# Recurrence steps placed inside the groups of products, and eight instead of four feature tiles of the output projection done block by block

## The diff under test

The list gets entries `("part", item, kt)`: the group is begun and stopped ahead of product kt, the steps of a slot are put there, and the group goes on behind them. A slot stands where its share of the unit's projection time is reached, ahead of or inside a group, and no longer behind the group; ScalarE and VectorE pass over a "part". In the output projection tiles 0 to 7 go tile by tile and 8 to 15 block by block (0 to 11 and 12 to 15 before), and the column sum and the norm of a finished block come four tiles earlier in the next block.

```diff
@@ all_items
         for i, item in enumerate(dense):
+            if k and i in groups and i != groups[0]:
+                span = group_time(R, item)
+                while done < len(slots) and (done * total / len(slots) < past + span or i == groups[-1]):
+                    kt = int((done * total / len(slots) - past) / span * 8) * 2
+                    if slots[done]:
+                        if 0 < kt < 16:
+                            out.append(("part", item, kt))
+                        out += slots[done]
+                    done += 1
+                past += span
             out.append(item)
-            if k and i in groups:
-                past += group_time(R, item) if i != groups[0] else 0.0
-                upto = len(slots) if i == groups[-1] else int(past / total * len(slots))
-                for s in slots[done:upto]:
-                    out += s
-                done = upto
@@ column_order
-    return [(nt, b) for nt in range(12) for b in range(R.nb)] + [(nt, b) for b in range(R.nb) for nt in range(12, 16)]
+    return [(nt, b) for nt in range(8) for b in range(R.nb)] + [(nt, b) for b in range(R.nb) for nt in range(8, 16)]
@@ tables, and the loops over column_order of TensorE and ScalarE
-        if nt == 13 and b:
+        if nt == 9 and b:
@@ tensor
-            def features(key, wv, c0, m, h):
+            begun = {}
+            def features(key, wv, c0, m, h, upto=KT):
                 n = h.shape[2]
                 o = begin(key)[0:m, 0:n]
-                for kt in range(KT):
+                for kt in range(begun.get(key, 0), upto):
                     ins = pe.matmul(o, lhsT=wv[:, kt, c0:c0 + m], rhs=h[:, kt, :], start=kt == 0, stop=kt == KT - 1)
-                ins.then_inc(gemm_done, 1)
+                begun[key] = upto
+                if upto == KT:
+                    ins.then_inc(gemm_done, 1)
...
+                elif kind == "part":
+                    group(it[1], it[2])
@@ vector
-                if b == 0 or x >= 12 * NB:
+                if b == 0 or x >= 8 * NB:
                     w.wait_ge(x1_in[nt // 4], 64)
...
-                if nt == 14 and b:
+                if nt == 10 and b:
                     norm_columns(b - 1, C_NFFN, HT, b, h2_ready)
```

More of the change, by code:

```diff
@@ L629, in transposes, with tokens @@
                     ins.then_inc(gemm_done, 1)
-            def tokens(it):
+            def tokens(it, upto=KT):
                 t0, t1 = TT[it[2]]
@@ L638, in tokens @@
                 h = hx(t0, t1)
-                for kt in range(KT):
+                for kt in range(begun.get(it, 0), upto):
                     ins = pe.matmul(o, lhsT=h[:, kt, :], rhs=wv[:, kt, :], start=kt == 0, stop=kt == KT - 1)
-                ins.then_inc(gemm_done, 1)
+                begun[it] = upto
+                if upto == KT:
+                    ins.then_inc(gemm_done, 1)
             def o_bank_free(k, i):
@@ L760, in step, with group @@
                     ins.then_inc(os_done, 1)
+            def group(it, upto=KT):
+                kind = it[0]
+                if kind == "V":
+                    tokens(it, upto)
+                elif kind in ("K", "Q"):
+                    k, b, dt = it[1:]
+                    span = TB[b] if kind == "K" else TQ[b]
+                    if k == 0:
+                        normed(*span)
+                    if UNITS[k][0]:
+                        wv = slab((kind, k), 4096).rearrange("p (k n) -> p k n", k=KT)
+                        features(it, wv, dt * 128, 128, hx(*span), upto)
+                    else:
+                        wv = slab(("QK", k), 4096).rearrange("p (k n) -> p k n", k=KT)
+                        features(it, wv, 0 if kind == "Q" else 128, 128, hx(*span), upto)
+                elif kind == "G":
+                    wv = slab(("G", it[1]), 4096).rearrange("p (k n) -> p k n", k=KT)
+                    features(it, wv, it[3] * 128, 128, hx(*TQ[it[2]]), upto)
+                else:
+                    ma = slab(("MA", it[1]), 4096).rearrange("p (k n) -> p k n", k=KT)
+                    features(it, ma, 0 if it[3] == "ga" else 128, 128, HT[:, :, FB[it[2]][0]:FB[it[2]][1]], upto)
             w.wait_ge(consts_ready, 1)
@@ L769, in tensor @@
                     features(it, slab(("GD",), 256).rearrange("p (k n) -> p k n", k=KT), 0, 16, hx(*TB[it[1]]))
[L770 to L788, removed]
+                elif kind in ("V", "K", "Q", "G", "M"):
+                    group(it)
+                elif kind == "part":
+                    group(it[1], it[2])
                 elif kind == "E":
@@ L1059, in scalar @@
                         ins.then_inc(e_ready, 1)
-                elif kind not in ("N", "K", "Q", "EC"):
+                elif kind not in ("N", "K", "Q", "EC", "part"):
                     step(it)
@@ L1362, in vector @@
                         dve.memset(EQ[h % 2][:, 1024:T_OWN], 128.0 ** -0.5).then_inc(e_ones, 1)
-                elif kind not in ("V", "G", "M", "E", "GD"):
+                elif kind not in ("V", "G", "M", "E", "GD", "part"):
                     step(it)
```

## The computation

```python
h = rmsnorm(x, norm_mix)                         # 2048 features
q, k, v, g, gates = split(h @ w_in)              # one projection, 11280 columns
# per head, branch A (GLA, 4 heads) and branch B (RetNet, 4 heads), in chunks:
o = (q * decay) @ S + tril(q @ k.T * decay) @ v
S = decay_chunk * S + (k * decay).T @ v
y_a = (norm(o_a) * silu(g_a)) @ w_gla_up
y_b = (norm(o_b) * silu(g_b)) @ w_ret_up
m = sigmoid(gate_a) * y_a + sigmoid(gate_b) * y_b
x = x + m @ w_out                                # the output projection
h2 = rmsnorm(x, norm_ffn)
x = x + (silu(h2 @ w_gate) * (h2 @ w_up)) @ w_down
return rmsnorm(x, norm_final), S                 # prompt: 4 x 2048 tokens; samples: 128 x 1, own S
```

## Where the time went without the edit

| | before |
|---|---|
| median of 3 runs | 2209.63 us |
| the profiled execution's own time | 2211.9 us |
| its span, slowest core (core 3) | 2210.3 us |
| spans of all cores | 2204.8 to 2210.3 us |
| mean granted clock, even / odd cores | 0.976 to 0.977 / 0.988 to 0.992 |
| PE busy | 2067.9 us, 94% |
| DVE busy | 638.5 us, 29% |
| ACT busy | 472.9 us, 21% |

### Its profile

The page is one execution under the profiler, slowest core; times in us unless marked ns, Lnnn a source line. Parts: engine busy times, 40 slices in busy tenths (PEclk is TensorE's granted clock), DMA queues, the critical chain, the costliest instruction groups (busy, mean ns, idle before and its releaser), DMA issues.

```text
span 2210.3 us, 29584 instructions; the slowest of 8 cores (2204.8 to 2210.3 us)
## 1 busy us (share of the span) xinstructions
PE 2067.9 (94%) x11274; PEld 1080.2 (49%) x11274; DVE 638.5 (29%) x1169; ACT 472.9 (21%) x1001; POOL 81.8 (4%) x156
## 2 busy tenths in 40 slices
PE   2999999998888889999999899999999999999997
PEld 2647565564654644444444344444444444444445
DVE  3743443533322313221213520121002100210047
ACT  2423233242442524011111210000000000000045
POOL 0000000000000000000000000000000000000000
PEclk9999999999999999999999999999999999999998
DMA  7532413222222222455464413444434442443354
GB/s 196 195 61 56 80 22 63 39 44 44 39 42 41 40 51 47 93 112 109 88 153 80 76 39 77 72 91 77 77 55 88 94 77 46 79 82 77 57 101 153
DMA packets 34433, 171.85 MB, mean 78 GB/s; under 512 B 3296, under 2 KB 10224, under 8 KB 20336
## 3 DMA queue, kind: packets, MB, share of 16 engines
q0 software_dynamic: 21488, 132.21, 33.3%
q1 hardware_dynamic: 12800, 37.67, 5.0%
HBM read 292.11 MB, written 9.96 MB: 137 GB/s over the span
## 4 chain that ended last, share of the span: by engine, by line
PE 88%; DVE 4%; issue 3%; ACT 3%; DMA 2%; DVEq 0%; ACTq 0%; POOLq 0%; SPq 0%; POOL 0%
PE ps L617 54%; PE ps L825 18%; PE ps L640 8%; PE ps L812 5%; DMA arena<-w_rec 1%; ACT arena L946 1%; DVE arena L1143 1%; DMA arena<-xo 1%; DVE arena L1153 1%; PE ps L688 0%; PE ps L737 0%; PE ps L739 0%; PE ps L628 0%; DVE arena L1406 0%; DVE arena L1346 0%
## 5 line engine op out<-in xcount | busy, mean ns | idle before, releaser
L617 PE MATMUL ps<-arena 128*128 128x512 bf16 x5568 | 1226.6, 380 | 8.8 <-DVE arena L1406 8.8
L617 PEld LDWEIGHTS ps<-arena 128*128 128x128 bf16 x5568 | 542.5, 98 | 646.7 <-issue 15.1
L825 PE MATMUL ps<-arena 128*128 128x512 bf16 (+3 forms) x2096 | 417.8, 362 | 6.6 <-DVE arena L1426 4.6
L825 PEld LDWEIGHTS ps<-arena 128*128 128x128 bf16 x2096 | 203.4, 98 | 221.8 <-issue 12.3
L640 PE MATMUL ps<-arena 128*128 128x256 bf16 x2048 | 250.0, 278 | 1.0 <-ACT arena L1030 1.0
L1117 ACT ACTIVATE arena<-ps 128x512 f32<-128x512 f32 x88 | 52.5, 597 | 772.1 <-PE ps L617 772.1
L640 PEld LDWEIGHTS ps<-arena 128*128 128x128 bf16 x2048 | 201.1, 100 | 30.0 <-issue 2.2
L1426 DVE TENSOR_TENSOR arena<-arena,ps 128x512 bf16<-128x512 f32 x88 | 60.4, 687 | 536.3 <-PE ps L617 536.3
L1388 DVE TENSOR_TENSOR arena<-arena,ps 128x512 f32<-128x512 f32 (+3 forms) x176 | 112.3, 638 | 263.4 <-PE ps L825 263.4
L812 PE MATMUL ps<-arena 128*128 128x512 bf16 x512 | 114.6, 379 | 1.1 <-DVE arena L1248 1.1
L1380 DVE TENSOR_TENSOR arena<-ps,arena 128x512 f32<-128x512 f32 x64 | 44.3, 691 | 208.4 <-PE ps L812 204.7
(11 more groups left out here) (96 smaller groups left out, 921.5 us busy)
## 6 DMA issues: line engine op xcount, KB each, us to landing
arena<-w_rec POOLq DMA_DIRECT2D x28, 1024.0 KB, 9.2
arena<-w_fd POOLq DMA_DIRECT2D x32, 704.0 KB, 6.9
arena<-w_fg POOLq DMA_DIRECT2D x20, 1024.0 KB, 7.5
arena<-w_fu POOLq DMA_DIRECT2D x20, 1024.0 KB, 9.2
arena<-w_ma POOLq DMA_DIRECT2D x16, 1024.0 KB, 8.7
arena<-xo SPq DMA_DIRECT2D x8, 1024.0 KB, 13.7
arena<-xp SPq DMA_DIRECT2D x8, 1024.0 KB, 6.0
arena<-w_mu POOLq DMA_DIRECT2D x16, 512.0 KB, 8.8
```

Source lines behind the costliest of these rows:

```text
L617: ins = pe.matmul(o, lhsT=wv[:, kt, c0:c0 + m], rhs=h[:, kt, :], start=kt == 0, stop=kt == KT - 1)
L825: ins = pe.matmul(o, lhsT=wv[:, kt, (nt % 2) * 128:(nt % 2) * 128 + 128], rhs=MT[:, kt, t0:t1], start=kt == 0, stop=kt == nk - 1)
```

## A guess before measuring

TensorE, busy for 94% of the span, was taken as the limit, so its standing still counts: 2209.6 - 45 (recurrence steps) - 9 (output projection) = 2156 us on odd cores; even cores set 2158 us, range 2132 to 2188.

## Measured

New time over old: 0.9737, so faster.

The changed kernel takes 2152.05 us (median of 4 runs) against 2210.43 us before, a ratio of 0.9737 (95% interval 0.9718 to 0.9756): 2.6% faster.

What follows compares the result with a forecast made beforehand.

Steps and rivals of the forecast that it cites:

- The first step: Recurrence steps on odd cores: spread inside projection groups, they lose four fifths of 56.0 us of TensorE waits, 45 us.
- four fifths: Share of the 56.0 us of TensorE waits at odd cores' recurrence steps expected to go, 45 us.
- not bunching but queues: Recurrence waits are ScalarE and VectorE queues; even cores keep nearly all, kernel ends at 2200 us; within 2% 0.33.
- The second step: Output projection, odd cores: six groups, 21 us, cover the 16 us norm, so the feed-forward's 8.8 us wait goes.
- The third step: Even cores' recurrence steps: half of 96.6 us of waits goes, 48 us; they end near 2158 us and set it.
- need their time in any order: Even cores' sample steps hang on VectorE's updates, whose time order cannot change, so only half the waits, 48 us, go.

## Looking back

### Why the prediction came out at the right time, and where it was wrong

**The main cause.** In the kernel before, TensorE met the steps of the recurrence in bunches behind a group of products, and stood still at them, since VectorE and ScalarE, which go through the same list in order, had not yet made their inputs or emptied their bank. Placing the steps one by one inside the groups took the waits on an odd core from 61.6 to 27.5 us. This part alone gave 2165.23 us (45 us less), the whole change 2152.05 us. Of the 34.1 us, 29 fell away from 485 us on (475 us after), where the keys and queries of the head that is projected beside the steps are not rotated (45.6 to 16.5 us), and only 5 ahead of that (16.0 to 11.0 us).

**The first step, waits at the steps on the odd cores: right in sum, too narrow in mechanism.** The prediction said that four fifths of 56.0 us would go, 45 us, because a step would no longer stand right behind the one that its input comes from. The stretch with the recurrence became 45.6 us shorter. But only 34.1 of 61.6 us of waits at the steps went, and 2.1 us at other places; 9.4 us came as less busy time for the same matmuls, a term that the sum did not have. Part of it is plain: a matmul of 512 columns is listed with 379 ns, and they start 216 ns apart (sixteen in 3.62 us), so each time that TensorE stops, some 0.16 us more lie open that otherwise overlap. 32 waits fewer (64 to 32 at these steps) make, by estimate, 5.1 us of that; the rest of the 9.4 us wasn't traced to a cause. The profile models where a matmul ends, so the split into waits and busy time is the model's, and the 45.6 us are not. The Trainium skill, "TensorE: Matmul & The Clock Gate", sections "Single matmul latency" and "Back-to-back issue gap", gives (398 + N) / 2.4 ns for one matmul and N / 2.4 + 2.5 ns from one to the next, by estimate 379 and 216 ns at 512 columns; this case's 379 and 216 ns agree. The second section also puts a sustained stream of 512 columns at about 131 ns each; here sixteen in 3.62 us are 216 ns each, and the measurement decides.

So the sum was met in part by luck: a share that was 11 us too high was made up by two terms that were left out. The step that failed is the share. "Four fifths" held roughly for the waits behind the key copies ("o" 17.6 us to 0, "kvp" 17.7 to 8.9), but not for "kt", the largest of the rows, which went from 26.3 to 18.6 us. The distance was too large as well: steps 1.2 us of products apart, as the prediction had it, follow from 46 half groups over 68 slots, which the list has for the first three heads only; for the other five it has 34 or 38, some 0.9 us.

What "kt" waited for was in part another thing than a step that had just been handed over. In the kernel before all 26.3 us lie from 489 us on. A common one (six times), VectorE and then TensorE on core 5:

```profile
591.73 0.69 DVE L1209 TENSOR_TENSOR arena<-ps,arena 128x512 bf16<-128x512 f32 x1 [2.79 <-PE ps L617]
592.34 0.47 DVE L1286 SCALAR_TENSOR_TENSOR arena<-arena,ps 128x256 f32<-128x256 f32 x1
592.73 0.48 DVE L1143 TENSOR_SCALAR arena<-ps,arena 128x256 bf16<-128x256 f32 x1
```

```profile
593.35 0.22 PE L696 MATMUL ps<-arena 128*128 128x128 bf16 x1 [1.62 <-DVE arena L1143]
```

From the group's end at 591.6 us VectorE empties that group, then updates the state (for which it needs the step "kv", handed over at 591.46 us), then frees the bank that "kt" wants. So the emptying of the group and the bunch both have a share in it. Such waits are gone with spreading: from 475 us on 10.4 of the 26.3 us are left, of them 6.6 us in three waits of 2.2 us, where VectorE and ScalarE first make the decay table of the next head. But 8.2 us came anew, in twelve waits of 0.6 to 0.8 us ahead of 475 us, where "kt" had not waited: there VectorE's rotation of a group, 2.6 us, now stands ahead of the step that frees the bank. Moving all steps, in bunches, through the group showed how much the place matters: ahead of the group "kt" waited 3.40 us at nine places and the kernel took 2271.4 us; at the middle 1.67 us and 2187.73 us; near the end the kernel took 2186.8 us, no better. The rival that the prediction named ("not bunching but queues") is thus half of the truth: the waits stood in VectorE's and ScalarE's queues, and spreading shortened them. On the odd cores (means) the runs divide the gain so: 12 us for the projection (2206.6 to 2194.8 us), 11 us for bunches moved from behind the groups to their middle (to 2183.4 us), and 35 us for spreading (to 2148.8 us), the largest part.

**The second step, the norm of the first block: right, but for a small term.** 8.8 us of TensorE's wait ahead of the feed-forward were to go because six groups of 3.5 us cover the 16 us of the norm. The wait is gone, also with the projection changed alone, and the stage is 9.7 us shorter (11.4 us when changed alone). The prediction missed a small term: after the 8.8 us of standing still the clock was granted at 0.61 in the next 6.4 us, and the first 64 products of the feed-forward took 16.43 us, then 13.98 us: 2.4 us came back on top. In the whole change 1.7 us of it were lost again to a lower clock at the start of the projection (0.84 over 10.4 us).

The kernel before, core 5, over the 6.4 us behind the wait:

```profile
1265.60:1272.00 6.40, 6.38 (x19) 2.37 (x20) 1.66 (x3) 0.86 (x2) 0.00 (x0) 0.61 0.00 0
```

**The third step, the even cores: wrong.** The prediction counted on half of 96.6 us, 48 us, and said that the even cores would end near 2158 us and set the time. They ended at 2115.7 to 2120.5 us, 87 us earlier than before, and the odd cores set the time. The idle time ahead of the three steps that it counted (sample updates, the transposes of the normed chunk, "kt") fell by 56 us (96.6 to 40.6), and the whole stretch with the recurrence became 77.2 us shorter. The views of core 0, before and after, from 80 us to the first up-projection:

```profile
80.00:819.90 739.90, 613.36 (x4493) 428.00 (x4492) 380.43 (x1015) 433.19 (x1046) 17.50 (x33) 0.96 0.65 179
```

```profile
80.00:742.70 662.70, 597.50 (x4499) 419.13 (x4497) 383.06 (x1016) 439.80 (x1051) 16.97 (x32) 0.98 0.72 199
```

PE stands still 61.3 us less (126.5 to 65.2 us) and is busy 15.9 us less with the same products, at a granted clock of 0.98 instead of 0.96.

The argument that the sample updates "need their time in any order" failed: the wait for them fell from 41.5 to 17.9 us. Their work is the same; presumably TensorE no longer asks for the next update while the last still waits its turn, but no run takes this apart. How much of the 15.9 us is clock and how much is ends of matmuls that nothing overlaps was not taken apart.

**Why the time was hit all the same.** The odd cores' own sum in the prediction was 2156 us, from 45 and 9 us; measured were 45.6 and 9.7 us, the first with the luck told above. The error on the even cores, some 39 us, was of no account as it went the safe way: that is luck too.

### What to carry to other kernels

When an engine that sets the time runs a side chain between its groups, look up for each wait what the releasing engine did in the time ahead: here it was often not the chain's own work alone but also the emptying of the group that had just ended. Steps handed over singly, at even distances and inside the groups, cost nothing visible to split and were worth 35 us over bunches in the middle of the groups; bunches moved by one group, from behind it to ahead of it, made the kernel slower by 70 us (2201.79 to 2271.4 us, both with the new projection), so a placement rule is tried at more than one offset. And when a program has two kinds of cores, a part's worth is read on the kind that ends last: the new projection gave 8 us alone and 13 us behind the other part, and the bunches ahead of the groups made the even cores 19 us faster and the odd ones 72 us slower.

### What the hardware showed that was not expected

With all steps ahead of the groups, TensorE on core 5 waited 3.4 us at nine places. Behind six of them it ran on at a lower granted clock (0.54 to 0.78 over 6.3 us; at worst sixteen products in 6.49 instead of 3.62 us), behind three the clock stayed at 1.00. It fell to 0.73 behind two waits of 2.4 and 2.5 us and stayed at 1.00 behind another of 2.5 us. After waits of 1.67 us, with the steps at the middle, the next sixteen took 3.62 us. So a wait's length alone does not tell whether slow products follow; here they came to about 15 us at eight places, on top of 113 us of waits. The Trainium skill, "TensorE: Matmul & The Clock Gate", section "What's actually happening", tells of a half-rate state after idleness; this trace agrees where the clock fell (0.54 after 3.4 us of standing still), and at three of the nine places it did not fall.

Splitting an accumulation of sixteen products to let other matmuls write other banks cost nothing visible: sixteen whole take 3.62 us, and the parts of one with steps between them run at the same 0.216 us each. On the changed kernel, core 5:

```profile
327.78 1.46 PE L626 MATMUL ps<-arena 128*128 128x512 bf16 x6
329.07 0.28 PE L728 MATMUL ps<-arena 128*128 128x128 bf16 x2
```

The part of six starts at 327.78 and the step behind it at 329.07 us, 1.29 us for six products.
